# Hybrid mLSTM block on eight cores: the input and forget gates computed beside head 0's values instead of as products of their own

## What was changed

The tile `gates` is no longer a product of its own. The 32 gate columns are put behind the 256 value columns of heads 0 and 1, so that each of the ten value parts of head 0 multiplies 288 columns; these values come first among the items of head 0. The gate chain works on 128 tokens x 160 (2 directions x 8 heads x 10 chunks) and stands in head 0. The long cumulative sum over tokens becomes products with triangular matrices (`gate_sums`) and a short scan. Head 0's mLSTM steps move into head 1. One token tile is turned behind each of sixteen products. Between c 0 and wc 7 the low halves alternate between DVE and POOL.

```diff
@@ order of the heads' items and steps
+        values = [("v", part) for part in range(PARTS["v"])]
+        if g == 0:
+            order = values + order
+        elif g % 2 == 0:
+            order += values
+STEPS = {0: {}, 1: {("k", 0): ("turn -1",), ("k", 2): ("outer -1",), ("q", 0): ("out0 -1", "out1 -1", "norm -1")},
+         2: {("k", 0): ("turn_h -2",), **EVEN}}
@@ plan
-        if j == GATES_AT:
-            add("gates", entries=3)
+            if (kind, g) == ("v", 0):
+                add("gates", entries=0)
@@ token_tiles
-    return range(KT + 2 * slot, KT + 2 * slot + 2) if 0 <= slot < KT else ()
+    return (KT + slot,) if 0 <= slot < 2 * KT else ()
@@ which low halves POOL makes
-    if TILE["c", GATES_AT] <= n < TILE["k", 0]:
-        return n % 3 != 0
-    if TILE["k", 0] <= n < TILE["mgm", 3]:
+    if TILE["v", 0] <= n < TILE["mgm", 3]:
         return True
     return n == TILE["c", 0] or n > TILE["b", 0] and n % 2 == 0
@@ PE
+            def gate_sums():
+                pe.wait_ge(logs_ready, 1)
+                for q in range(2):
+                    for b in range(NB):
+                        nc.tensor.transpose(ps[0:64, B_S, (NB * q + b) * P:(NB * q + b + 1) * P], pad[:, q, b, :], ident[:, :])
+                half = H * NCH
+                mm(ps[:, B_G, 0:2 * half], ones[:, :], g_sum, start=True, stop=False)
+                for d, tri in enumerate((behind, ahead)):
+                    ins = mm(ps[:, B_G, d * half:(d + 1) * half], tri, g_l[:, d * half:(d + 1) * half], start=False, stop=d == 1)
+                ins.then_inc(row_sums, 1)
+            def turn_peak():
+                pe.wait_ge(peak_ready, 1)
+                nc.tensor.transpose(ps[0:64, B_T, 0:P], peak, ident[:, :]).then_inc(peak_turned, 1)
+            def spread_peak():
+                pe.wait_ge(peak_diag_ready, 1)
+                mm(ps[:, B_T + 1, 0:64], ones[0:64, :], peak_diag, start=True, stop=True).then_inc(peak_spread, 1)
             def turn_rows():
-                blocks = [g_e[:, c * P:(c + 1) * P] for c in range(NCH)]
-                blocks += [w[:, c * P:(c + 1) * P] for w in (w_i, w_em) for c in range(NB)]
+                blocks = [w[:, c * P:(c + 1) * P] for w in (w_i, w_em) for c in range(NB)]
...
+                    if g == 0:
+                        weights(TILE["gates"])
...
+                if (kind, g, part) == ("v", 0, 5):
+                    turn_masks()
+                if (kind, g) == ("k", 0) and part:
+                    {1: gate_sums, 2: turn_peak}[part]()
+                elif (kind, g) in (("q", 0), ("o", 0)):
+                    {"q": spread_peak, "o": turn_rows}[kind]()
@@ ACT
+            def gate_logs():
+                act.wait_ge(row_abs, 1)
+                fn(g_e, g_e, ACT.Exp).then_inc(row_exp, 1)
+                act.wait_ge(row_exp, 1)
+                fn(g_s, g_e, ACT.Ln, bias=1.0).then_inc(row_ln, 1)
+                fn(g_u, g_e, ACT.Identity, bias=1.0).then_inc(row_ln, 1)
@@ DVE, behind its own work of an item
+                    if g:
+                        weighted_values(g)
+                    else:
+                        gate_values()
+                if (kind, g, part) == ("v", 0, 4):
+                    gate_masks()
+                if (kind, g, part) == ("k", 0, 1):
+                    gate_peak()
+                if (kind, g, part) == ("k", 0, 2):
+                    window_maxima()
+                if (kind, g) == ("q", 0):
+                    gate_arguments()
+                if (kind, g) == ("o", 0):
+                    gate_columns()
+                    weighted_values(0)
```

More of the change, by code:

```diff
@@ L134, in steps_behind @@
 def steps_behind(kind, g, part):
-    names = [s.split() for s in (ODD if g % 2 else EVEN).get((kind, part), ())]
+    names = [s.split() for s in STEPS.get(g, ODD if g % 2 else EVEN).get((kind, part), ())]
     return [(name, g + int(back)) for name, back in names if g + int(back) >= 0]
@@ L890, in _ @@
             for j in range(KT):
[L891 to L895, removed]
-                    for part, (lo, width) in enumerate(((0, 512), (512, 512), (T, TC))):
-                        act.wait_ge(full, e + part + 1)
-                        fn(g_i[:, lo:lo + width], bank(e + part, width)[0:64], ACT.Identity, bias=gbias[:, 0:1])
-                        nc.scalar.copy(g_f[:, lo:lo + width],
-                                       bank(e + part, width)[64:128]).then_inc(freed[(e + part) % RING], 1)
                 for c in "cxb":
@@ L990, in _ @@
                 n, e = TILE[kind, g], ENTRY[kind, g] + part
-                if part == 0 and (kind, g) != ("q", 0):
+                if part == 0:
                     hi_split(n + AHEAD)
@@ L1031, in _ @@
                         need(act, vw_ready, 2 * g)
+                    if part == 0 and g == 0:
+                        act.wait_ge(*drained(ENTRY["wc", KT - 1]))
+                    if g == 0:
+                        src = ps[:, e % RING, 2 * P:2 * P + 32].rearrange("p (q d h) -> p q d h", d=2, h=H)
+                        for d in range(2):
+                            slot = (7 - part if part < NL else 17 - part, part if part >= NL else (part - 2) % NL)[d]
+                            nc.scalar.copy(gates[:, :, d, :, slot], src[:, :, d, :])
                     nc.scalar.copy(v_tok[:, part, :, 0:P],
@@ L1251, in advance @@
-            def advance(rows, n):
-                for _ in range(n):
-                    next(rows, None)
-            rows = iter(())
-            def start_rows():
-                for part in range(3):
-                    dve.wait_ge(*drained(ENTRY["gates"] + part))
-                dve.wait_ge(rows_in, 32)
-                chain.step(vec.tensor_scalar(g_f[:, :], g_f[:, :], gbias[:, 1:2], None, ALU.add))
-                vec.scalar_tensor_tensor(out=g_e[:, :], in0=g_f[:, :], scalar=-1.0, in1=g_f[:, :],
-                                         op0=ALU.mult, op1=ALU.min).then_inc(row_abs, 1)
-                yield
-                dve.wait_ge(row_exp, 1)
-                dve.wait_ge(consts, N_CONSTS)
-                yield from gate_rows()
+            by_slot = [a.rearrange("p (d h c) -> p d h c", d=2, h=H) for a in (g_e, g_s, g_keep)]
@@ new lines, in gate_masks @@
+            def gate_masks():
+                dve.wait_ge(rows_in, 64)
+                dve.wait_ge(consts, N_CONSTS)
+                for q in range(2):
+                    vec.tensor_scalar(gate_b_diag[:, 64 * q:64 * q + 64], ident[0:64, 0:64], gate_b[:, q:q + 1], None,
+                                      ALU.mult).then_inc(gate_b_ready, 1)
+                chain.step(vec.tensor_scalar(behind, late[:, :], 1.0, None, ALU.min))
+                chain.step(vec.tensor_scalar(ahead, early[:, :], 1.0, None, ALU.min))
+                dve.wait_ge(masks_turned, 1)
+                chain.step(vec.tensor_copy(keep_tok, ps[:, B_T, 0:64].rearrange("p (d r) -> p d r", r=32)[:, :, 0:NCH]))
+                chain.step(vec.tensor_copy(gate_b_bc, ps[:, B_T, 64:64 + P].rearrange("p (q d r) -> p q d r", q=2, r=32)[
+                    :, :, :, 0:H]))
+                for d, at, chunks in SEGMENTS:
+                    n = at.stop - at.start
+                    chain.step(vec.tensor_copy(by_slot[2][:, d, :, at],
+                                               keep_tok[:, d, chunks].unsqueeze(1).broadcast_to([P, H, n])))
+                chain.step(vec.tensor_scalar(g_mask, g_keep, 1.0, BIG, ALU.subtract, ALU.mult))
@@ L1701, in _ @@
                         inverse_root(ROOT_AT[j, c])
-            for n in range(TILE["mgc", 0], TILE["k", 0]):
+            for n in range(TILE["mgc", 0], TILE["v", 0]):
                 lo_split(n + AHEAD)
```

275 lines of the change are left out of this document (152 added, 123 removed).

## The program it belongs to

```python
p = h @ W_in                     # h: 1024 latent + 256 context tokens x 1024, one projection for all branches
# columns of p: q, k, v (8 heads x 128 each), 32 gate columns, o, three of the short convolution (b, c, x), two merge gates
q, k = silu(conv3(p_q)), silu(conv3(p_k)) / sqrt(128)
g  = p_g + g_b                   # 4 gates x 8 heads per token: input and forget gate of each direction
ig, lf = g[0], log_sigmoid(g[1]) # and g[2], g[3] for the backward direction
# mLSTM, each direction: b = cumsum(lf); every weight is exp(b_t - b_s + ig_s - running maximum),
# the context's tokens come first, and each latent token reads the state of all tokens ahead of it
y_c = (b * conv3(c * x_in)) @ W_c_out
merged = (sigmoid(g_m) * (A @ W_m_out) + sigmoid(g_c) * y_c) @ W_o
x = x + gate * merged ; x = x + gate * conv_ffn(...)
```

## Where the time went without the edit

| | |
|---|---|
| median of 3 runs | 807.06 us (806.82 to 808.3) |
| profiled execution, its own time | 807.65 us |
| span of its slowest core, core 0 | 806.1 us (the eight cores: 797.9 to 806.1) |
| PE busy | 744.1 us, 92% of the span |
| DVE, ACT, POOL busy | 540.6, 430.5, 393.2 us |
| large weight transfers | 179 of 512 KB, median 4.8 us from issue to landing |

### Its profile

One profiled execution on the slowest core, in us unless ns is written; L12 is line 12 of the kernel. 1 busy time (PEld: TensorE's weight loads), 2 busy tenths in 40 slices (PEclk: granted clock), 3 DMA queues, 4 the chain that ended last, 5 costly groups with the idle time before them and its releaser, 6 DMA issues.

```text
span 806.1 us, 17200 instructions; the slowest of 8 cores (797.9 to 806.1 us)
## 1 busy us (share of the span) xinstructions
PE 744.1 (92%) x5500; PEld 704.7 (87%) x5500; DVE 540.6 (67%) x1027; ACT 430.5 (53%) x889; POOL 393.2 (49%) x376
## 2 busy tenths in 40 slices
PE   3788999778999999999999999999898978999995
PEld 3688989768999899999899889989898958999994
DVE  3477836896135567546854586457566788999996
ACT  4577745242437465645656365547444425666653
POOL 0025345868831343233350355034454557887873
PEclk9679999899999999999999999999999969999998
DMA  8996344325563943444473534342456444888850
GB/s 239 294 241 224 112 124 153 109 107 178 162 123 115 77 159 93 144 71 114 134 129 86 126 105 111 101 117 94 157 140 223 135 183 171 264 277 260 277 191 28
DMA packets 37848, 123.93 MB, mean 154 GB/s; under 512 B 4496, under 2 KB 8752, under 8 KB 37760
## 3 DMA queue, kind: packets, MB, share of 16 engines
q1 hardware_dynamic: 37168, 120.83, 51.9%
q0 software_dynamic: 528, 1.97, 1.0%
q10 hardware_dynamic: 64, 0.03, 0.0%
HBM read 122.25 MB, written 0.56 MB: 152 GB/s over the span
## 4 chain that ended last, share of the span: by engine, by line
PE 58%; DVE 17%; issue 12%; DMA 4%; POOL 4%; ACT 3%; DVEq 1%; SPq 0%; ACTq 0%; POOLq 0%
PE ps L517 16%; PE ps L519 15%; PE ps L518 15%; DMA w_raw<-in_wts 4%; PE ps L672 4%; POOL w_lo L1663 3%; DVE f_lo L1142 3%; DVE cv_a L1582 2%; ACT w_hi L837 1%; PE ps L683 1%; DVE cv_b L1582 1%; DVE w_lo L1142 1%; PE ps L587 1%; PE ps L656 1%; PE ps L684 1%
## 5 line engine op out<-in xcount | busy, mean ns | idle before, releaser
L1663 POOL TENSOR_TENSOR w_lo<-w_raw,w_hi 128x256 fp32r<-128x256 f32 x284 | 260.1, 948 | 264.3 <-ACT w_hi L837 264.0
L517 PE MATMUL ps<-h_hi,w_hi 128*128 128x256 f32 (+2 forms) x664 | 212.2, 320 | 11.3 <-POOL w_lo L1663 11.0
L518 PE MATMUL ps<-h_lo,w_hi 128*128 128x256 f32 (+2 forms) x664 | 207.2, 312 | 0.0
L519 PE MATMUL ps<-h_hi,w_lo 128*128 128x256 f32 (+2 forms) x664 | 207.1, 312 | 0.0
L517 PEld LDWEIGHTS ps<-h_hi,w_hi 128*128 128x128 f32 x664 | 129.6, 195 | 18.6 <-issue 12.1
L837 ACT CAST w_hi<-w_raw 128x1024 fp32r<-128x1024 f32 x113 | 117.5, 1046 | 41.0 <-DMA w_raw<-in_wts 28.3
L519 PEld LDWEIGHTS ps<-h_hi,w_lo 128*128 128x128 f32 x664 | 129.2, 195 | 6.3
L518 PEld LDWEIGHTS ps<-h_lo,w_hi 128*128 128x128 f32 x664 | 129.2, 195 | 6.2
L517 PE MATMUL ps<-w_hi,h_hi 128*128 128x256 f32 x320 | 90.4, 283 | 0.0
L1142 DVE TENSOR_TENSOR w_lo<-w_raw,w_hi 128x1024 fp32r<-128x1024 f32 x42 | 55.9, 1333 | 51.0 <-ACT w_hi L837 49.8
L519 PE MATMUL ps<-w_hi,h_lo 128*128 128x256 f32 x320 | 89.9, 281 | 0.0
(11 more groups left out here) (264 smaller groups left out, 1695.1 us busy)
## 6 DMA issues: line engine op xcount, KB each, us to landing
w_raw<-in_wts SPq DMA_DIRECT2D x179, 512.0 KB, 4.8
f_raw<-in_wts SPq DMA_DIRECT2D x32, 512.0 KB, 4.9
x_in<-in_x SPq DMA_DIRECT2D x4, 512.0 KB, 8.6
x_in<-in_x SPq DMA_DIRECT2D x1, 2048.0 KB, 13.8
m_bc<-m_rows SPq DMA_DIRECT2D x16, 128.0 KB, 10.3
a_bc<-a_rows SPq DMA_DIRECT2D x16, 128.0 KB, 13.6
x_in<-in_ctx SPq DMA_DIRECT2D x1, 1024.0 KB, 6.3
x_win<-in_x POOLq DMA_DIRECT2D x1, 1024.0 KB, 10.4
```

What stands on the lines that cost most here:

```text
L517: mm(dst, s_hi, m_hi, start=first, stop=False)
L518: mm(dst, s_hi, m_lo, start=False, stop=False)
L519: return mm(dst, s_lo, m_hi, start=False, stop=last)
L1663: ins = gp.tensor_tensor(slots(n)[1][:, part], raw(n)[:, part], slots(n)[0][:, part].bitcast(F32), ALU.subtract)
```

## On the chip

The edit saved 1.6% of the run time.

The changed kernel takes 794.42 us (median of 4 runs, 792.68 to 867.4), the kernel before 806.94 us beside it: ratio 0.9839, 95% interval 0.9817 to 0.9862, so 13 us (11 to 15) or 1.6% less. 791 us and 0.88 for faster were forecast. In some executions, such as the one of 867.4 us, some of the cores hold a lower clock and take some per cent longer; the ratios leave out most of these, and stretches are compared only on cores at the higher clock.

The account below looks back on a forecast made before the run. PE was taken as the bound, busy nine tenths of the span. Terms -14.1 - 14.0 - 6.0 + 3.5 + 1.4 + 2.8 + 10.5 = -15.9 us gave 791 us for the median; 780 to 803 holds 0.8.

Parts of the forecast that it names:

- The gate products: The product `gates`, from 101.19 us to the next product at 115.31, is removed from PE: -14.1 us.
- the waits: Between 115 and 195 us, PE's waits for low halves of POOL and DVE and for `z_lo` go: -14.0 us.
- the clock: Between 142 and 195 us, PE's clock that fell behind the waits returns to 1.00: -6.0 us.
- 288 columns: In the value parts, 240 PE instructions get 288 columns in place of 256, estimated at 132.9 ns each: +3.5 us.
- Small steps: On PE, `gate_sums` and small steps such as `turn_masks` are added, less transposes saved: +1.4 us (0.5 to 3).
- in time by 2.4: Ahead of `gate_sums`, the logarithms are ready 8.9 us behind the last value part, 2.4 us before PE needs them.
- First value part: At the first value part PE waits about 2.2 us for the gates tile's low half, 0.6 for clock: +2.8 us.
- Turn 0: At `turn 0` PE waits 8.0 us for head 0's k from DVE, plus 2.5 us of clock: +10.5 us.
- Everything behind it on PE ... only shifts: Behind `turn 0`, PE's out and norm of head 0 and head 1's other parts move later at no added cost.
- cost at nothing: Behind `turn 0`, ACT's row DMAs and the broadcasts have until `out0`, 25 us further on: priced at nothing.
- the second: Rival: between c 4 and wc 7, half of the old 20.0 us of waits and clock stays; 801 us, chance 0.15.
- The third: Rival: the chain in head 0 is longer than priced, PE waiting 10 us more; 801 us, chance 0.15.

Follow-up runs that it names:

- the gates buffer: Changed kernel with the gates tile loaded into the fifth raw buffer, not behind the first value tile in buffer 0: median 791.57 us, ratio 0.9797.

## Review

### Why the prediction was right, and where a size was off

- **The gate products, -14.1; the waits, -14.0; the clock, -6.0.** Right together: -33.1 us against -34.1 (first stretch of the table, without the new wait). The 1.0 us between them is the size of the two waits for POOL's low halves that stay on four cores; on those PE was not free of waits from 101 us to the end of wc 7, as it was forecast to be. The reason was right in the main, the chain on DVE, with 14.5 us of the 20; the rest came from POOL's share of the low halves and, by the rows, from the chain's functions on ACT, which the prediction did not name.
- **288 columns, +3.5.** Right: 132.5 ns against 132.9, 3.4 us.
- **Small steps, +1.4.** `gate_sums` took from 228.61 to 229.68, 1.1 us as estimated. But the logarithms were not "in time by 2.4": they came 11.7 us behind the last value part and not 8.9, and PE waited 0.5 us. The step that was mis-sized is the price of a small DVE step, 0.45 us with the handover: 16 of them took 9.9 us, 0.62 each. The first began 0.9 us behind the last value part, and 0.9 us of waiting for ACT came in between; the 8.9 us had no price for the start. Beside POOL's low halves, which start at 218.66, steps with two operands took 0.68 us:

```profile
218.27 0.33 DVE L1306 SCALAR_TENSOR_TENSOR vw<-k_tok 128x160 f32<-128x160 f32 x1
...
224.08 0.68 DVE L1317 TENSOR_TENSOR vw<-vw 128x160 f32<-128x160 f32 x1
```

- **First value part, +2.8.** The wait was right, 2.2 us, though the times given for it make only 4.5 + 4.5 + 1.5 - 8.7 = 1.8; the gates buffer showed its cause. The clock behind it cost 1.6 and not 0.6.
- **Turn 0, +10.5.** The wait was right, 8.1 against 8.0 (35.8 - 27.6 would be 8.2), with k ready 36.5 us behind the last value part (35.8 forecast) and PE there at 28.6 (27.6). The thirteen steps of the chain ahead of k's edges (not twelve, as said above) took 7.6 us where 7.9 were priced. The clock cost about 2.0 (transposes, products and the next key part take 9.6 us to 263.11, against 7.6 at the pitches of before) and not 2.5.
- **"Everything behind it on PE ... only shifts", and the broadcasts "cost at nothing".** This is the step that missed. From the values to head 7's turn 16.0 us more were forecast; it was 18.3 in the mean of the eight cores and 20.2 on the page's core. There PE's waits are 10.4 us and not 8.0: 0.3 us at L750 and 1.4 us at L721 in head 2, 0.5 us at `gate_sums`, 0.1 more at `turn 0`. The value products take 5.1 us more and not 4.1, the small steps 1.5 and not 1.4, and the rest of PE's work 3.3 and not 2.5, most of it behind `turn 0`, where the granted clock is 0.50 from 253.5 to 257.0 us. On the other cores the wait at L721 is 0 to 1.5 us. The experiments showed how much more this step hid: a queue that is held 33 us, and steps of heads 0 to 2 at which much of each removed wait came back.
- **The rivals.** None came true as written. The sign of the second, low halves of POOL among PE's waits, is there on four cores, with 2.0 to 2.2 us each and not 10. The third, a longer chain, named the right mechanism for the logarithms, at a price of 0.5 us and not 10. Here the rule of the Trainium skill (SBUF — State Buffer, "Who interferes with whom") agrees with the trace: POOL took 8.95 us for 12 pieces, 0.75 each, and DVE's two-source steps 0.68 us against 0.33; beside the chain's long steps it was POOL that slowed, to 1.29 us a piece.

### What to carry to other kernels

The engine that a wait names may be only the one that was held up: take work away from each suspect in turn before moving anything. A wait that is removed pays only up to the next one on the same chain, so add up what the chain needs from end to end, the queue of the loads too, before pricing single waits. A queue that waits for a late result holds back every load behind it, so look at what stands behind a broadcast or a store in the same queue.

### What the runs showed of the hardware

- A product's price grew in line with its columns between 256 and 512: 118.5 ns, 132.5 ns with 288, 233.8 ns (the earlier trace rows and the rows above).
- Four broadcasts of 128 KB each, issued together at 242.72 to 244.03 us, landed 5.8, 9.6, 13.2 and 16.9 us behind their issue, one after another. A 512 KB load behind four such broadcasts in one queue and issued within 2 us of them took 16.8 to 20.3 us to land, in either kernel, against 4.5 us in the median.
- DVE's 128x160 steps with two operands took twice as long beside POOL's low halves (0.68 us) as one without (0.33), while POOL's pieces hardly changed (0.75 against 0.71). Beside longer DVE steps POOL's pieces slowed: 8 of them took 9.39 us from 245.35 us on, 1.17 each, beside `weighted_values` and the last steps of k.
